# A two-block transformer kernel: norms, routing and head norms between its stages rearranged, and the experts' rows moved to GpSimd's DMA queue

## What was changed

- Norms: square sums, roots and scaling are done per block or pair of blocks while the stage before is still multiplying, where they were done for all four blocks behind it. Root computation has fewer steps.
- Routing: the logits are computed as 36 x 512 and turned back, the per-expert prefix is a chain of shifted additions, the total comes before the ranks, and the gate's softmax comes after the destinations.
- Experts: GpSimd issues the loads of the rows and the stores of the outputs; SyncE issues weights, and near the end also the first two weight tiles of the next stage.
- Combine: rows, means, roots and norms of the blocks are interleaved, the first weight tile of the next stage is split by ScalarE and VectorE in place of GpSimd.
- Second block: meetings of all engines at the mixer borders are replaced by waits for single results. GpSimd scales three blocks of the mLSTM output; the head norms of the second differential part are done between steps of the first part's attention, and the output norm of the first between steps of the second's.

```diff
         def vector_rms_root(v, r):
             v.wait_ge(*after(r.stage, "sum", r.nb - 1))
-            ms = r.ms[:, 0:r.nb]
-            v.tensor_scalar(ms, ms, 1.0 / D, 1e-6, ALU.mult, ALU.add).then_inc(*VECTOR.up())
-            vector_root(v, r.stage, ms, r.nb)
+            vector_root(v, f"{r.stage} 0", r.ms[:, 0:r.nb], r.nb, 1.0 / D, 1e-6)
...
-        def scalar_normal(a, r, ready=None):
-            scalar_rms_root(a, r, ready)
-            scalar_rms_out(a, r)
+        def scalar_normal(a, r, ready):
+
+            scalar_rms_square(a, r, 0, ready)
+            scalar_rms_square(a, r, 1, ready)
+            scalar_root(a, f"{r.stage} 0", r.ms[:, 0:2])
+            scalar_rms_square(a, r, 2, ready)
+            scalar_rms_xn(a, r, 0)
+            scalar_rms_square(a, r, 3, ready)
+            scalar_root(a, f"{r.stage} 1", r.ms[:, 2:4])
+            scalar_rms_xn(a, r, 2, part=1)
             scalar_turn(a, r.stage, KD, r.dst, r.gain)
 
-        def vector_normal(v, r):
-            vector_rms_root(v, r)
-            vector_rms_out(v, r)
+        def vector_normal_first(v, r):
+            vector_rms_part(v, r, 0, (0, 1))
+
+        def vector_normal_last(v, r):
+            vector_rms_part(v, r, 1, (2, 3))
             vector_turn(v, r.stage, KD, r.dst, r.gain)
...
-        def scalar_norm(a, stage, r, mean, var):
-            a.wait_ge(*after(stage, "mean"))
-            for b in range(NB):
-                a.activation(x[:, b, :], r[:, b, :], ACT.Square, bias=mean[:, b:b + 1],
-                             accum_out=var[:, b:b + 1]).then_inc(*SCALAR.up(stage, "var", b))
-            scalar_root(a, stage, var)
-
-        def vector_norm(v, stage, r, sums, mean, var, gain, shift):
-            own(v, VECTOR).tensor_reduce(mean, sums, AX_X, ALU.add).then_inc(*VECTOR.up())
-            own(v, VECTOR).tensor_scalar(mean, mean, -1.0 / D, None, ALU.mult).then_inc(*VECTOR.up(stage, "mean"))
-            v.wait_ge(*after(stage, "var", NB - 1))
-            v.tensor_scalar(var, var, 1.0 / D, 1e-5, ALU.mult, ALU.add).then_inc(*VECTOR.up())
-            vector_root(v, stage, var, NB)
-            for b in range(NB):
-                own(v, VECTOR).scalar_tensor_tensor(x[:, b, :], r[:, b, :], mean[:, b:b + 1], gain, ALU.add,
+        def scalar_var(a, stage, r, mean, var, b):
+            a.wait_ge(*after(stage, "mean", b))
+            a.activation(x[:, b, :], r[:, b, :], ACT.Square, bias=mean[:, b:b + 1],
+                         accum_out=var[:, b:b + 1]).then_inc(*SCALAR.up(stage, "var", b))
+
+        def vector_mean(v, stage, total, mean, b):
+            own(v, VECTOR).tensor_scalar(mean[:, b:b + 1], total, -1.0 / D, None, ALU.mult).then_inc(
+                *VECTOR.up(stage, "mean", b))
+
+        def scalar_norm_root(a, stage, var, b, n=1):
+            scalar_root(a, f"{stage} {b}", var[:, b:b + n])
+
+        def vector_norm_root(v, stage, var, b, n=1):
+            v.wait_ge(*after(stage, "var", b + n - 1))
+            vector_root(v, f"{stage} {b}", var[:, b:b + n], n, 1.0 / D, 1e-5)
+
+        def vector_norm(v, stage, r, mean, var, gain, shift, b, parts=1):
+            for part in range(parts):
+                c = slice(part * D // parts, (part + 1) * D // parts)
+                own(v, VECTOR).scalar_tensor_tensor(x[:, b, c], r[:, b, c], mean[:, b:b + 1], gain[:, c], ALU.add,
                                                     ALU.mult).then_inc(*VECTOR.up())
-                own(v, VECTOR).scalar_tensor_tensor(x[:, b, :], x[:, b, :], var[:, b:b + 1], shift, ALU.mult,
-                                                    ALU.add).then_inc(*VECTOR.up(stage, "x", b))
+                own(v, VECTOR).scalar_tensor_tensor(x[:, b, c], x[:, b, c], var[:, b:b + 1], shift[:, c], ALU.mult,
+                                                    ALU.add).then_inc(*VECTOR.up(stage, "x", b, part))
...
                 half = slice(t * 512, (t + 1) * 512)
+                if t and o:
+                    vector_norm_root(v, "n1", var1, o - 1)
                 v.wait_ge(*after("O", "sum", t, o))
                 v.scalar_tensor_tensor(r1[:, o, half], x[:, o, half], ALPHA, banks.of("O", t, o)[:, :], ALU.mult, ALU.add,
                                        accum_out=sums1[:, o, t:t + 1]).then_inc(*VECTOR.up("O", "out", t, o))
+                if t:
+                    total = sums1[:, o, 0:1]
+                    own(v, VECTOR).tensor_tensor(total, total, sums1[:, o, 1:2], ALU.add).then_inc(*VECTOR.up())
+                    vector_mean(v, "n1", total, mean1, o)
+                    if o == 0:
+                        v.wait_ge(*after("gb1"))
+                    else:
+                        vector_norm(v, "n1", r1, mean1, var1, gb1[:, 0, :], gb1[:, 1, :], o - 1)
             vector_linear(v, "O", empty)
-            v.wait_ge(*after("gb1"))
-            vector_norm(v, "n1", r1, sums1[:, :, :], stage1[:, 0:NB], stage1[:, NB:2 * NB], gb1[:, 0, :], gb1[:, 1, :])
+            vector_norm_root(v, "n1", var1, NB - 1)
+            vector_norm(v, "n1", r1, mean1, var1, gb1[:, 0, :], gb1[:, 1, :], NB - 1, parts=2)
             end("O", "dve")
...
-        def sync_rows(sp, z, j):
+        def gpsimd_rows(g, z, j):
             if j - N_XG >= z.blocks[0]:
-                sp.wait_ge(*after(z.tag, "xg read", j - N_XG))
-            sp.dma_start(xg[j % N_XG][:, :], x_dram[j * ROWS:(j + 1) * ROWS, :]).then_inc(*z.gathered[j % N_XG].up(z.tag, "gathered", j))
+                g.wait_ge(*after(z.tag, "xg read", j - N_XG))
+            g.dma_start(xg[j % N_XG][:, :], x_dram[j * ROWS:(j + 1) * ROWS, :]).then_inc(*z.gathered[j % N_XG].up(z.tag, "gathered", j))
+
+        def gpsimd_experts(g, z):
+
+            for j in z.blocks:
+                if j + N_XG <= z.blocks[-1]:
+                    gpsimd_rows(g, z, j + N_XG)
+                for half in range(2):
+                    g.wait_ge(*after(z.tag, "yo", j, half))
+                g.dma_start(y_dram[j * ROWS:(j + 1) * ROWS, :], yo[j % N_YO][:, :]).then_inc(
+                    *z.stored[j % N_YO].up(z.tag, "stored", j))
+            for i in range(N_YO):
+                g.wait_ge(*z.stored[i].now())
 
         def sync_experts(sp, z, expert):
             first, end_ = z.blocks[0], z.blocks[-1]
-
-            def gate_up_behind(j):
+            for j in z.blocks:
                 if j + N_RING <= end_:
                     e = expert(j + N_RING)
                     sp.wait_ge(*after(z.tag, "gu read", j, 1))
                     sync_gate_up(sp, z, j + N_RING, e)
-
-            def rows_behind(j):
-                if j + N_XG <= end_:
-                    sync_rows(sp, z, j + N_XG)
-            rows_behind(first)
-            gate_up_behind(first)
-            rows_behind(first + 1)
-            for j in z.blocks:
-                gate_up_behind(j + 1)
-                rows_behind(j + 2)
-                if j + N_DOWN <= end_:
-                    e = expert(j + N_DOWN)
-                    sp.wait_ge(*after(z.tag, "down read", j))
-                    sync_down(sp, z, j + N_DOWN, e)
-                for half in range(2):
-                    sp.wait_ge(*after(z.tag, "yo", j, half))
-                sp.dma_start(y_dram[j * ROWS:(j + 1) * ROWS, :], yo[j % N_YO][:, :]).then_inc(
-                    *z.stored[j % N_YO].up(z.tag, "stored", j))
-            for i in range(N_YO):
-                sp.wait_ge(*z.stored[i].now())
+                if j >= first + 1 and j - 1 + N_DOWN <= end_:
+                    e = expert(j - 1 + N_DOWN)
+                    sp.wait_ge(*after(z.tag, "down read", j - 1))
+                    sync_down(sp, z, j - 1 + N_DOWN, e)
+                if z is FIRST and j == end_ - 1:
+                    sp.wait_ge(*after(z.tag, "gu read", j, 1))
+                    for i in range(N_RAW):
+                        load(sp, first_of_second + i)
...
         def tensor_route(pe):
-            meet(pe, "O")
-            tensor_turn(pe, "route", KD, x_block)
+            for b in range(NB - 1):
+                pe.wait_ge(*after("n1", "x", b, 0))
+            tensor_turn(pe, "route", KD, x_block, ready=lambda k: ("n1", "x", NB - 1, k * 2 // KD))
+            bank = take(pe, ("route",), ("lgT",))
             pe.wait_ge(*after("wr lo"))
-            pe.wait_ge(*after("route", "lo", KD - 1))
+            for k in range(KD):
+                pe.wait_ge(*after("route", "lo", k))
+                ins = product3(pe, bank[0:NG + NE, :], (wr.hi[:, k, :], wr.lo[:, k, :]), (hT.hi[:, k, :], hT.lo[:, k, :]),
+                               k == 0, k == KD - 1)
+            ins.then_inc(*TENSOR.up("route", "sum"))
+            bank = take(pe, ("logits",), ("lg",))
+            pe.wait_ge(*after("lgT"))
             for b in range(NB):
-                bank = take(pe, ("route", b), ("lg", b))
-                blk = slice(b * P, (b + 1) * P)
-                for k in range(KD):
-                    ins = product3(pe, bank[:, 0:NG + NE], (hT.hi[:, k, blk], hT.lo[:, k, blk]),
```

(166 more changed lines are left out.)

315 lines of the change are left out of this document (170 added, 145 removed).

## What the kernel has to compute

```python
def second_block(x, mem, ...):
    for l in range(DEPTH_2):
        h = rms_norm_2(x, norm_mix[l])
        if l % 2 == 0:
            x = x + even_mixer(h, ...)
        else:
            x = x + odd_mixer(h, ...)
        x = x + memory_cross_attention(rms_norm_2(x, norm_cross[l]), rms_norm_2(mem, norm_mem[l]), ...)
        x = x + conv_ffn(rms_norm_2(x, norm_ffn[l]), ffn_w_up[l], ffn_conv_w[l], ffn_conv_b[l], ffn_w_down[l])
    return x
```

## The kernel as it stood

| | |
|---|---|
| median of 3 runs | 2715.09 us (2710.62 to 2721.67) |
| profiled execution, its own time | 2703.21 us |
| its span in the profile | 2701.4 us |
| TensorE busy | 2312.9 us (86%) |
| VectorE busy | 1382.4 us (51%) |
| ScalarE busy | 1032.3 us (38%) |
| GpSimd busy | 136.9 us (5%) |
| HBM read and written | 275.25 MB and 38.33 MB |

### Its profile

The page is one execution under the profiler, slowest core; times in us unless marked ns, Lnnn a source line. Parts: engine busy times, 40 slices in busy tenths (PEclk is TensorE's granted clock), DMA queues, the critical chain, the costliest instruction groups (busy, mean ns, idle before and its releaser), DMA issues.

```text
span 2701.4 us, 29146 instructions
## 1 busy us (share of the span) xinstructions
PE 2312.9 (86%) x11308; PEld 1854.8 (69%) x11308; DVE 1382.4 (51%) x2367; ACT 1032.3 (38%) x1615; POOL 136.9 (5%) x102
## 2 busy tenths in 40 slices
PE   7999787479888298988979999989896698899999
PEld 5787566445444187866768887878775687788877
DVE  1326353557665565385655554345456655455533
ACT  2324242156554325233543332233344444333331
POOL 2000100000000210110000000012000000000000
PEclk8799889589999599988989999989889899999999
DMA  7329211489996320101212332231210122132222
GB/s 232 115 72 214 48 63 74 170 289 363 359 357 212 126 94 23 41 32 47 94 47 94 102 101 91 97 117 47 75 47 1 47 79 78 60 96 94 94 94 78
DMA packets 137918, 308.23 MB, mean 114 GB/s; under 512 B 16643, under 2 KB 84227, under 8 KB 124815
## 3 DMA queue, kind: packets, MB, share of 16 engines
q1 hardware_dynamic: 123504, 259.10, 28.1%
q0 software_dynamic: 14272, 47.20, 5.9%
HBM read 275.25 MB, written 38.33 MB: 116 GB/s over the span
## 4 chain that ended last, share of the span: by engine, by line
PE 57%; DVE 10%; DMA 8%; ACT 4%; issue 3%; POOL 0%; SPq 0%; DVEq 0%; POOLq 0%; ACTq 0%
PE bank L348 15%; PE bank L349 15%; PE bank L350 15%; PE bank L344 7%; DMA xg<-rows_in 7%; PE bank L548 2%; PE bank L746 1%; PE bank L1663 1%; PE bank L1664 1%; DVE prob_df L809 1%; ACT w_hi L504 1%; DVE prob_na L809 1%; DVE w_lo L414 0%; DVE prob_ml L2196 0%; ACT w_hi L409 0%
## 5 line engine op out<-in xcount | busy, mean ns | idle before, releaser
L414 DVE TENSOR_TENSOR w_lo<-raw,w_hi 128x2048 fp32r<-128x2048 f32 (+1 forms) x107 | 246.9, 2308 | 396.3 <-ACT w_hi L409 396.3
L409 ACT CAST w_hi<-raw 128x2048 fp32r<-128x2048 f32 (+1 forms) x107 | 202.6, 1894 | 414.3 <-PE bank L350 414.3
L348 PE MATMUL bank<-hT_hi,w_hi 128*128 128x512 f32 x888 | 348.7, 393 | 0.0
L349 PE MATMUL bank<-hT_lo,w_hi 128*128 128x512 f32 x888 | 347.7, 392 | 0.0
L350 PE MATMUL bank<-hT_hi,w_lo 128*128 128x512 f32 x888 | 347.3, 391 | 0.0
L348 PE MATMUL bank<-w_hi,hT_hi 128*128 128x512 f32 (+4 forms) x832 | 301.3, 362 | 6.9 <-DVE gates_of L2049 3.0
L349 PE MATMUL bank<-w_lo,hT_hi 128*128 128x512 f32 (+4 forms) x832 | 300.0, 361 | 0.0
L350 PE MATMUL bank<-w_hi,hT_lo 128*128 128x512 f32 (+4 forms) x832 | 299.9, 360 | 0.0
L348 PEld LDWEIGHTS bank<-hT_hi,w_hi 128*128 128x128 f32 x888 | 168.2, 189 | 36.8 <-issue 1.7
L350 PEld LDWEIGHTS bank<-hT_hi,w_lo 128*128 128x128 f32 x888 | 168.0, 189 | 35.1
L349 PEld LDWEIGHTS bank<-hT_lo,w_hi 128*128 128x128 f32 x888 | 168.0, 189 | 34.7
(11 more groups left out here) (599 smaller groups left out, 3871.3 us busy)
## 6 DMA issues: line engine op xcount, KB each, us to landing
gate_up<-in_w_experts SPq DMA_DIRECT2D x64, 1024.0 KB, 26.8
raw<-in_ffn_w_up SPq DMA_DIRECT2D x88, 512.0 KB, 4.4
down<-in_w_experts SPq DMA_DIRECT2D x32, 1024.0 KB, 26.4
raw<-in_ffn_w_down SPq DMA_DIRECT2D x22, 1024.0 KB, 4.8
rows_in<-qB POOLq DMA_DIRECT2D x1, 12032.0 KB, 64.3
raw<-in_ev_w_in SPq DMA_DIRECT2D x10, 1024.0 KB, 5.6
xg<-rows_in SPq DMA_DIRECT2D x32, 256.0 KB, 25.9
rows_out<-yo SPq DMA_DIRECT2D x32, 256.0 KB, 25.7
```

Of the source, the lines that this page charges most:

```text
L348: pe.matmul(dst, w[0], m[0], start=start, stop=False)
L349: pe.matmul(dst, w[0], m[1], start=False, stop=False)
L409: a.copy(h.hi[:, 0:n], raws[i % N_RAW][:, 0:n]).then_inc(*SCALAR.up("w hi", i))
L414: v.tensor_tensor(h.lo[:, 0:n], raws[i % N_RAW][:, 0:n], h.hi[:, 0:n].bitcast(F32), ALU.subtract).then_inc(*VECTOR.up("w lo", i))
```

## Measured

The kernel now needs 3.9% less time.

The kernel after takes 2610.3 us, median of 4 (2601.7 to 2617.7), against 2714.4 us, median of 4, for the kernel before: ratio 0.961, 95% interval 0.958 to 0.965, some 104 us less. The profiled execution after took 2617.7 us, the longest of its four; that of before, 2703.2 us, was shorter than all four that its median is taken from.

A forecast was written before the change was run, and what follows sets the result against it. Bounds: TensorE waiting on small VectorE/ScalarE chains between stages, little DMA during routing with the ring full, saturated DMA from 580 to 840 us. Terms summed to minus 80, 5 taken back: 2715 - 75 = 2640 us, range 2605 to 2685.

The forecast's parts named there:

- the sum of the borders: Forecast savings at the stage borders outside the experts' stage: 67 us, or 71 with 4 for the clock.
- 5 us were taken back: Whole kernel: 5 us of the summed 80 us saving given up for added waits and table switches.
- Moving the rows to another queue brings nothing in mid-stage, since the bytes set the pace: Experts, 580 to 840 us: DMA engines saturated, so a separate row queue gains nothing there.
- Rows stuck behind weights leave experts to be worked off at the end, minus 9: End of experts: rows 27 us behind weights delay buffered experts; own queue should leave some 17 us: minus 9.
- Routing, minus 16: Routing: 512-wide logits, exp off the chain, counts before ranks, prefix by five short additions: estimated minus 16 us.
- First layer norm, minus 10: First layer norm: blocks 0 to 2 normalized behind the last matmuls, about 9 of 19.1 us waiting stay.
- Combine, minus 11: Combine, 59.4 us of waiting: variances and squares (4.6 and 4.3 us) go behind the normalizations, minus 11 us.
- Second block, minus 30: Second part: mLSTM border minus 7, feed-forward and mixer norms minus 9, second differential heads minus 10, last mixer border minus 4.
- Shorter idle stretches, minus 4 for the clock: Whole kernel: shorter idle stretches leave less work at the 0.5 clock seen from 500 to 560 us, minus 4.
- The way to the other side, row loads issued too late by GpSimd: Experts: late row fetches cost 3 us more each, 96 us over 32, giving 2736 us; chance of slower 0.04.

## Looking back

### Why the prediction held, and where its sum was off

The forecast was 2640 us, 75 less than before; measured were 2610.3 us, 104 less, inside the range of 2605 to 2685. That is 5 us inside the near end of the range. The direction was right, and so was the sum of the borders, but partly by luck: in the two traces they gave 66.5 us where 67 were forecast (71 with 4 for the clock), with routing 10 us above its term, the second block 8 below and the first layer norm 4 below. The largest error is the experts' stage, for which 9 us were forecast and 24 came.

**Main cause.** The gain has two parts. The rebuilt borders: with them, but the row loads and stores put back into SyncE's queue, the kernel took 2634.4 us against 2711.4 for the kernel before, minus 77.0 us; the forecast for them was 71, before 5 us were taken back. The two traces account for 66.5 of it; the one before is of an execution some 11 us below the median. The queue of the rows: the remaining 24 us (2634.4 against 2610.3; 27 by the ratios to the kernel before on each chip), all of it due to the row loads. With only the stores put back among the weights the kernel took 2608.7 us; with loads and stores through ScalarE's queue 2606.2. With the rows moved to GpSimd's queue in the kernel before, and with it only the order of SyncE's waits, it took 2679.0 us against 2711.4.

**"Moving the rows to another queue brings nothing in mid-stage, since the bytes set the pace": wrong.** This is the step that failed: the prediction put the gain in the saturated part at nothing, and it is some 16 of the stage's 24 us. The trace shows a DMA share of 1.02 in the saturated part of both kernels, 258 us at 359 GB/s before and 252 us at 383 GB/s after. A full share says that packets are always in flight, not that they move as fast as they can. The 92.6 MB that before moved in its saturated part would take 241.8 us at 383 GB/s, 16 us less, an estimate from these rows. The experiments show what sets the rate:

- Row loads and stores among the weights: 349 GB/s. Down weights moved to GpSimd's queue beside that: 350. A second queue alone does nothing.
- Stores among the weights, loads in GpSimd's queue: 383. All rows in ScalarE's queue: 383.
- Row loads among the weights, asked for seven experts ahead, so that TensorE never waits for them within the stage (one execution): 355 GB/s while there were row loads, 421 after the last of them.

A row load slows whatever is in flight beside it, in whichever queue it stands. With the stores among the weights and the loads alone in GpSimd's queue, 303 GB/s passed from 683 to 686 us, while a load was in flight, against 418 and 412 in the stretches of 3 us before and behind it. In a queue of its own a load is through in about 3 us. With the rows among the weights the slow stretch lasts about 5 us for each expert (254 GB/s from 700 to 705 us, 421 from 705 to 710); loads and stores share a queue there, so that the slow stretches are the loads' is inferred. By these rates a load costs the rest some 0.8 us of its traffic in a queue of its own and some 2.0 us among the weights, an estimate; the difference of 1.2 us for each expert is of the size of the 27.3 us by which the stage of 32 experts grew. The weights' own packets of 8 KB are slower on average too: they last 342 ns on average in the kernel after and 383 with the rows among them (640 to 800 us). DMA from 640 to 800 us, first in the kernel after, then in the kernel with the rows back among the weights (queue: packets, MB, share of 16 engines):

```profile
q1 hardware_dynamic: 7104, 51.74, 84.7%
q0 software_dynamic: 2772, 9.06, 16.6%
```

```profile
q1 hardware_dynamic: 8855, 54.90, 101.4%
```

By these rows the queues together carried 60.8 MB in 101.3% of the engines' time after, and the single queue 54.9 MB in 101.4%. Why the chip does this is not settled: late rows are excluded as the reason for the lower rate, and so are the stores and the number of queues. What it is about a load of 64 rows of 4 KB is open. Stores of the same shape, in the same queue as the weights, did not slow the weights (418 GB/s), so shape and size alone don't explain it; loads of another shape, over all 128 partitions for one, were not tried.

The Trainium skill, page "Trainium Kernel Development and Optimization", section Key Constraints, says that issuing DMAs from several engines at once only saves the sequencer's issue time, since all run on the same 16 engines. The measurement differs here: 2606.2 and 2610.3 us with the row loads in a queue of their own, 2634.4 us without. It agrees on one point: a second queue that carries only down weights, with the rows left in the first, brought nothing (2640.0 us).

**"Rows stuck behind weights leave experts to be worked off at the end, minus 9": right in kind, the size only by subtraction.** Of the stage's 24 us some 8 are left beside the 16 of the rate. The end behind the saturated part fell from 34.9 to 9.5 us, while the ramp at the start grew from 24.3 to 31.8. Rows land 8.6 us after their issue in place of 25.9. With the rows among the weights and a ring of four, asking for them seven experts ahead in place of three made the stage 11.2 us shorter (325.8 to 314.6, one execution each), of which some 5 us come from the last 28 us of DMA traffic without row loads. The Trainium skill, page "DMA: Bandwidth & Descriptors", section "Queues, rings and completion order", says that each DMA engine takes turns between the queues that have work, packet by packet. The landings agree: a row load in a queue of its own overtakes the weights that are waiting.

**Routing, minus 16: mechanism right, size too small.** From the first transpose to the destinations it went from 53.2 to 26.8 us, minus 26.4. With the logits back in their old form of 96 narrow products it took 40.2 us, so this form is 13.4 us of it; it was named in the prediction and not priced by itself. The narrow products took 5.1 us per block of tokens, at a mean granted clock of 0.59 between 483 and 501 us, so mostly at the lower level of 1.2 GHz. Of the other 13.0 us, 9.5 are the chain behind the logits: from the bias step of the last block to the destinations it took 24.5 us before and 15.0 after. The remaining 3.5 us lie ahead of the logits.

**First layer norm, minus 10: 6.0.** 13.1 us of waiting stay and not 9. The prediction took blocks 0 to 2 as normalized while TensorE still multiplied. In the trace VectorE has fallen behind: it needs 4.9 us for each block, since the normalization of one block stands between the sums of the next two blocks, and the products of a block arrive every 2.7 us. The last product is over at 467.1 us, and the last block's sum starts only at 473.3 (start us, us; the sums of blocks 1, 2 and 3):

```profile
463.54 0.68 DVE L1461 SCALAR_TENSOR_TENSOR r<-x,bank 128x512 f32<-128x512 f32 x1
468.44 0.68 DVE L1461 SCALAR_TENSOR_TENSOR r<-x,bank 128x512 f32<-128x512 f32 x1
473.34 0.68 DVE L1461 SCALAR_TENSOR_TENSOR r<-x,bank 128x512 f32<-128x512 f32 x1
```

No run shows what adding all blocks' sums first would give.

**Combine, minus 11: 12.1.** Right, from 58.7 to 46.6 us.

**Second block, minus 30: 22.** The stretch with the second differential part and the last mixer border gave 14.1, as forecast (10 and 4). The stretch up to the mLSTM border gave 5.4 (forecast 7). The norms disappointed: the feed-forward waits fell from 6.9 to 4.5 us each and that in front of the second mixer from 6.9 to 5.1, where half was forecast (9 in all), and the stretch from the first mixer's border to the first differential part shrank by only 2.8 us. These are differences of two traces; none of them was tried by itself.

**Shorter idle stretches, minus 4 for the clock: not shown by itself.** The mean granted clock rose from 0.53 to 0.69 in the routing stretch and from 0.918 to 0.933 over the whole kernel. Whatever that gave is already in the terms above.

**The way to the other side, row loads issued too late by GpSimd, did not come.** The 96 us of that rival didn't arise. The loads are issued only behind the previous expert's output, but they land in 8.6 us, and TensorE waits for rows only once, for the first ones.

### What to carry to other kernels

A DMA share of 1 doesn't mean that the rate is at its ceiling (303, 383 and 421 GB/s all read 1.01 to 1.04 here): put the GB/s of the saturated stretch beside that of a neighbouring one with other traffic before writing "the bytes set the pace". Small loads that a compute engine needs soon belong in another queue than the large prefetched ones, where they are through sooner and slow the others for a shorter time; stores that nobody waits for may stay. A small matrix product whose many rows are taken as weights is worth turning round, so that the few columns are the weights, when it stands on a path on which nothing else runs. Work that is moved behind the running products takes its place in an engine's queue: compare its time per block with that of the products before counting it as hidden.

### What was not expected of the hardware

- 8 MB of row loads (256 KB each) among 96 MB of weight loads lowered the rate of the whole from 383 to 349 GB/s at the same DMA share; the same 8 MB of stores did not (383). With no row loads in any queue, weights and stores reached 421 GB/s.
- A row load slows the weights beside it even from another queue: 303 GB/s while one was in flight, 418 and 412 just before and behind, at a DMA share of 1.00 to 1.04.
- Moving a third of the weights to a second queue, with the row loads left in the first, changed nothing (349 and 350 GB/s).
- A hardware queue issued by ScalarE and GpSimd's software queue serve the row loads alike: 383 GB/s, landing in 7.7 and 8.6 us.
